# Gate matrices of a product-key expert layer: one float32r product of 256 columns a token, with the operand weighed on ScalarE

**Trace summary.** How to read it: one execution, slowest core, us unless ns; L and a number is a source line. 1 busy time by engine, 2 the same in 40 slices (tenths; PEclk the granted TensorE clock), 3 DMA queues, 4 the chain that set the end, 5 groups by cost and what they waited for, 6 DMA issues and landing times.

```text
span 2130.6 us, 28870 instructions
## 1 busy us (share of the span) xinstructions
PE 2110.1 (99%) x10536; PEld 1830.4 (86%) x10536; DVE 1444.4 (68%) x2711; ACT 853.4 (40%) x1295; POOL 1027.8 (48%) x574
## 2 busy tenths in 40 slices
PE   9999999999999999999999999999999999999999
PEld 7767888888777877899999999999998888888887
DVE  7973311110146995369998777778758899999997
ACT  5445422222353454343334444444433333333332
POOL 0303344444333434345567888888853444444441
PEclk9999999999999999999999999999999999999999
DMA  7202444444342222344347899998889999999996
GB/s 250 70 11 81 118 126 112 128 119 116 93 133 70 89 78 80 99 126 120 118 152 235 255 297 298 303 292 261 261 302 359 369 381 376 366 380 374 374 369 235
DMA packets 241656, 446.24 MB, mean 209 GB/s; under 512 B 102595, under 2 KB 152172, under 8 KB 241388
## 3 DMA queue, kind: packets, MB, share of 16 engines
q1 hardware_dynamic: 152992, 301.11, 42.5%
q0 software_dynamic: 55488, 134.83, 19.4%
q10 hardware_dynamic: 33036, 8.46, 1.9%
HBM read 401.38 MB, written 44.51 MB: 209 GB/s over the span
## 4 chain that ended last, share of the span: by engine, by line
PE 87%; DVE 5%; ACT 2%; DMA 1%; issue 1%; DVEq 0%; SPq 0%; ACTq 0%
PE bank L478 27%; PE bank L482 27%; PE bank L481 27%; PE bank L990 3%; PE bank L690 1%; DVE m L2146 1%; DMA wraw<-in_peer_u 1%; PE bank L962 1%; PE bank L678 1%; DVE xn L2147 0%; PE bank L899 0%; DVE isc L2147 0%; PE bank L530 0%; ACT sc L1369 0%; DVE vga L2185 0%
## 5 line engine op out<-in xcount | busy, mean ns | idle before, releaser
L1189 POOL TENSOR_TENSOR WL<-wraw,WH 128x1024 fp32r<-128x1024 f32 x172 | 439.9, 2560 | 695.3 <-ACT WH L1240 695.3
L1240 ACT ACTIVATE WH<-wraw 128x1024 fp32r<-128x1024 f32 x411 | 434.9, 1060 | 601.7 <-PE bank L478 472.7
L478 PE MATMUL bank<-XH,WH 128*128 128x384 f32 (+2 forms) x1840 | 663.9, 361 | 4.3 <-DVE WL L2465 3.5
L482 PE MATMUL bank<-XH,WL 128*128 128x384 f32 (+2 forms) x1840 | 653.1, 355 | 0.0
L481 PE MATMUL bank<-XL,WH 128*128 128x384 f32 (+2 forms) x1840 | 652.7, 355 | 0.0
L478 PEld LDWEIGHTS bank<-XH,WH 128*128 128x128 f32 x1840 | 346.7, 188 | 37.2 <-issue 5.3
L481 PEld LDWEIGHTS bank<-XL,WH 128*128 128x128 f32 x1840 | 346.7, 188 | 29.6 <-issue 1.0
L482 PEld LDWEIGHTS bank<-XH,WL 128*128 128x128 f32 x1840 | 346.1, 188 | 29.6
L2465 DVE TENSOR_TENSOR WL<-wraw,WH 128x1024 fp32r<-128x1024 f32 x239 | 292.0, 1222 | 81.5 <-ACT WH L1240 80.9
L478 PE MATMUL bank<-WH,GH 128*128 128x512 f32 x768 | 298.8, 389 | 0.0
L481 PE MATMUL bank<-WL,GH 128*128 128x512 f32 x768 | 298.8, 389 | 0.0
(11 more groups left out here) (324 smaller groups left out, 2552.3 us busy)
## 6 DMA issues: line engine op xcount, KB each, us to landing
wraw<-in_peer_u SPq DMA_DIRECT2D x128, 512.0 KB, 4.9
wraw<-in_peer_v SPq DMA_DIRECT2D x128, 512.0 KB, 7.1
activations<-ac SPq DMA_DIRECT2D x122, 192.0 KB, 3.9
ar<-activations SPq DMA_DIRECT2D x122, 192.0 KB, 4.8
gr<-gate_matrices SPq DMA_DIRECT2D x124, 128.0 KB, 6.1
wraw<-in_w_gate SPq DMA_DIRECT2D x22, 512.0 KB, 3.6
wraw<-in_w_up SPq DMA_DIRECT2D x22, 512.0 KB, 3.5
wraw<-in_w_down SPq DMA_DIRECT2D x22, 512.0 KB, 3.6
```

Of the source, the lines that this page charges most:

```text
L478: mm = pe.matmul(out, wh, xh, start=first, stop=False)
L482: return pe.matmul(out, wl, xh, start=False, stop=last)
L1189: pool.tensor_tensor(WL[:, u % NW, 0:m], wraw[:, u % NR, 0:m], WH[:, u % NW, 0:m].bitcast(F32), ALU.subtract).then_inc(s("w_lo"), 1)
L1240: act.activation(WH[:, u % NW, 0:k * n], wraw[:, u % NR, 0:k * n], ACT.Copy).then_inc(s("w_hi"), 1)
```

**Old kernel.**

- time, median of 3 runs: 2128.17 us (2127.6 to 2128.94)
- profiled execution, its own time: 2132.32 us
- span of its profile: 2130.6 us
- granted TensorE clock: 0.997
- busy share PE, PEld, DVE, ACT, POOL: 99%, 86%, 68%, 40%, 48%
- moved by DMA: 446.24 MB, mean 209 GB/s

**Computes.**

```python
expert = jnp.take_along_axis(cand_idx, pos, axis=-1)   # i * 128 + j
gate = jax.nn.softmax(best, axis=-1)
...
ub = u_tab[eb]                                          # rows of the experts
vb = v_tab[eb]
a = jax.nn.gelu(jnp.einsum('td,ted->te', xb, ub, preferred_element_type=jnp.float32))
return jnp.einsum('te,ted->td', (gb * a).astype(vb.dtype), vb)
```

**Patch.** Each token's product of two float32 matrices of 128 columns becomes one float32r product of 256 columns: the gates are split into a high part and a low remainder, and the moving operand holds the one-hots weighed by each. ScalarE weighs (eight activations of 128 columns a group, with the gate as scale) and copies the high half of the result to SBUF; VectorE adds the low half from PSUM into `Gs`, and no longer multiplies. A group takes two PSUM banks instead of one, and the ring of one-hots has two places instead of four.

```diff
-NQ = 4
+NQ = 2
...
-            hots = sb("hots", [P, NQ, 2, TOK4, P], F32, sc)
+            hots = sb("hots", [P, NQ, 2, TOK4, P], F32R, sc)
+            weighted = sb("weighted", [P, NQ, TOK4, 2, P], F32R, sc)
...
# TensorE, behind the up tile of slot x
                     for four in fours_of(x):
-                        out = take("gm", four)
-                        pe.wait_ge(s("hots_made"), four - FIRST_FOUR + 1)
                         q = four % NQ
-                        for r in range(TOK4):
-                            mm = pe.matmul(out[:, r * P:(r + 1) * P], hots[:, q, 1, r, :], hots[:, q, 0, r, :],
-                                           start=True, stop=True)
-                        full(mm, "gm", four)
+                        pe.wait_ge(s("hots_weighed"), four - FIRST_FOUR + 1)
+                        for pair in range(2):
+                            out = take("gm", four, pair)
+                            for r in range(2):
+                                both = weighted[:, q, 2 * pair + r, :, :].rearrange("p a n -> p (a n)")
+                                mm = pe.matmul(out[:, 2 * r * P:2 * (r + 1) * P], hots[:, q, 1, 2 * pair + r, :], both,
+                                               start=True, stop=True)
+                            full(mm, "gm", four, pair)
...
# ScalarE
                     activate(x)
...
+                    for four in fours_of(x + 1):
+                        weigh_hots(four)
                     for four in fours_of(x):
-                        copy_gates(four)
+                        copy_high(four)
+                    for four in fours_of(x - 1):
+                        store_gates(four)
                     activate_rows(x - FIRST_GATE_UP)
...
+            def weigh_hots(four):
+                act.wait_ge(s("hots_made"), four - FIRST_FOUR + 1)
+                for r in range(TOK4):
+                    tok, t = four * TOK4 + r, four * TOK4 // P
+                    for part, gate in enumerate((ghigh[:, tok:tok + 1], ijcol[:, t - 1, tok - t * P:tok - t * P + 1])):
+                        made = act.activation(weighted[:, four % NQ, r, part, :], hots[:, four % NQ, 0, r, :].bitcast(F32),
+                                              ACT.Copy, scale=gate)
+                made.then_inc(s("hots_weighed"), 1)
+
+            def copy_high(four):
+                for pair in range(2):
+                    if four >= FIRST_FOUR + 2:
+                        wait_read(act, ("gm", four - 2, pair))
+                    elif pair == 0:
+                        act.wait_ge(s("x_nat_made"), 1)
+                    parts = wait_full(act, ("gm", four, pair))[:, :].rearrange("p (t a i) -> p t a i", t=2, a=2)
+                    act.activation(high_part[:, four % 2, 2 * pair:2 * pair + 2, :], parts[:, :, 0, :], ACT.Copy).then_inc(
+                        s("high_copied"), 1)
...
-                act.activation(Gs[:, tt % 2, :, at:at + TOK4].rearrange("p i t -> p t i"),
-                               src[:, :].rearrange("p (t i) -> p t i", t=TOK4), ACT.Copy).then_inc(frees(("gm", four)), 1)
...
# VectorE
                     for four in fours_of(x):
                         if four >= FIRST_FOUR + NQ:
-                            wait_full(dve, ("gm", four - NQ))
+                            wait_full(dve, ("gm", four - NQ, 1))
                         q, tok = four % NQ, slice(four * TOK4, (four + 1) * TOK4)
...
-                        dve.tensor_tensor(hots[:, q, 0, :, :], hots[:, q, 0, :, :],
-                                          gcol[:, tok].unsqueeze(2).to_broadcast([P, TOK4, P]), ALU.mult).then_inc(
-                                              s("hots_made"), 1)
...
+                def add_gates(four):
...
+                    for pair in range(2):
+                        dve.wait_ge(s("high_copied"), 2 * (four - FIRST_FOUR) + pair + 1)
+                        parts = bank_of(("gm", four, pair))[:, :].rearrange("p (t a i) -> p i t a", t=2, a=2)
+                        dve.tensor_tensor(Gs[:, tt % 2, :, at + 2 * pair:at + 2 * pair + 2],
+                                          high_part[:, four % 2, 2 * pair:2 * pair + 2, :].rearrange("p t i -> p i t"),
+                                          parts[:, :, :, 1], ALU.add).then_inc(frees(("gm", four, pair)), 1)
...
                     low(unit_at[("u", x)] + 2)
+                    for four in fours_of(x - 1):
+                        add_gates(four)
                     if x == NEXP - 1:
                         low_weighed(0)
                     use_rows(x - FIRST_GATE_UP)
```

More of the change, by code:

```diff
@@ L417, in block_pair_kernel @@
             bsum = sb("bsum", [P, NT * PH], F32, sc)
-        ijcol, gcol = sq, rt
+        ijcol, ghigh = sq, rt
         iota16 = iota128[:, 0:SEL]
@@ L430, in block_pair_kernel @@
             Gs = sb("Gs", [P, 2, NEXP, GTOK], F32, sc)
-            hots = sb("hots", [P, NQ, 2, TOK4, P], F32, sc)
+            hots = sb("hots", [P, NQ, 2, TOK4, P], F32R, sc)
+            weighted = sb("weighted", [P, NQ, TOK4, 2, P], F32R, sc)
         gathered = y[:, :, :].rearrange("p (r a) n -> p r (a n)", r=NGATHER)
         gain_row = xn[:, :, :].rearrange("p a n -> p (a n)")
+        high_part = xn[:, :, :].rearrange("p a n -> p (a n)")[:, 0:2 * TOK4 * P].rearrange("p (f t i) -> p f t i", f=2, t=TOK4)
         gate_cells = gd.rearrange("x p (t a) -> (x p t) a", a=1)
@@ L1145, in _ @@
                             for four in range(NFOUR - NQ, NFOUR):
-                                wait_full(sp, ("gm", four))
+                                wait_full(sp, ("gm", four, 1))
                         if x >= LOAD_AT and (x - LOAD_AT) % 2 == 0:
@@ L1217, in _ @@
                     for four in range(NFOUR - NQ, NFOUR):
-                        wait_full(pool, ("gm", four))
+                        wait_full(pool, ("gm", four, 1))
                     for tt in range(TSCAT // GTOK, NGT - NGSTAY):
@@ L1694, in up_and_gates @@
                             act.activation(ijcol[:, 1, tok], src[:, P:2 * P], ACT.Copy)
-                            act.activation(gcol[:, tok], src[:, 2 * P:3 * P], ACT.Copy).then_inc(frees(("sel", t)), 1)
+                            act.activation(ghigh[:, tok].bitcast(F32R), src[:, 2 * P:3 * P], ACT.Copy).then_inc(
+                                s("gates_high"), 1)
                     activate(x)
@@ L1703, in up_and_gates @@
                         act.activation(flat, flat, ACT.Exp).then_inc(s("gate_exps"), 1)
+                    for four in fours_of(x + 1):
+                        weigh_hots(four)
                     for four in fours_of(x):
-                        copy_gates(four)
+                        copy_high(four)
+                    for four in fours_of(x - 1):
+                        store_gates(four)
                     activate_rows(x - FIRST_GATE_UP)
-            def copy_gates(four):
+            def weigh_hots(four):
[6 more added lines that the diff above has]
+                made.then_inc(s("hots_weighed"), 1)
@@ L1709, in copy_gates, with store_gates @@
+            def store_gates(four):
                 per = GTOK // TOK4
                 tt, at = four // per, four % per * TOK4
-                if at == 0 and tt >= TSCAT // GTOK + 2:
-                    act.wait_ge(s(f"g_out{tt - 2}"), 16)
-                src = wait_full(act, ("gm", four))
-                act.activation(Gs[:, tt % 2, :, at:at + TOK4].rearrange("p i t -> p t i"),
-                               src[:, :].rearrange("p (t i) -> p t i", t=TOK4), ACT.Copy).then_inc(frees(("gm", four)), 1)
@@ L1716, in copy_gates @@
                 if at + TOK4 == GTOK and tt < NGT - NGSTAY:
                     for n in range(tt * per, (tt + 1) * per):
-                        wait_read(act, ("gm", n))
+                        for pair in range(2):
+                            wait_read(act, ("gm", n, pair))
                     act.dma_start(gd.rearrange("i j t -> j i t")[:, :, tt * GTOK:(tt + 1) * GTOK], Gs[:, tt % 2, :, :]).then_inc(s(f"g_out{tt}"), 16)
@@ L2501, in hots_of @@
-                        dve.tensor_tensor(hots[:, q, 0, :, :], hots[:, q, 0, :, :],
-                                          gcol[:, tok].unsqueeze(2).to_broadcast([P, TOK4, P]), ALU.mult).then_inc(
-                                              s("hots_made"), 1)
+                        dve.tensor_tensor(hots[:, q, :, :, :],
+                                          iota128[:, :].unsqueeze(1).unsqueeze(1).to_broadcast([P, 2, TOK4, P]),
+                                          ijcol[:, :, tok].unsqueeze(3).to_broadcast([P, 2, TOK4, P]),
+                                          ALU.is_equal).then_inc(s("hots_made"), 1)
@@ new lines, in add_gates @@
+                def add_gates(four):
+                    per = GTOK // TOK4
+                    tt, at = four // per, four % per * TOK4
+                    if at == 0 and tt >= TSCAT // GTOK + 2:
+                        dve.wait_ge(s(f"g_out{tt - 2}"), 16)
```

(10 more changed lines are left out.)

**After the run.** The kernel needs nearly the same time, 0.48% more.

The changed kernel took 2142.45 us (median of 7 runs, 2134.18 to 2145.38), the kernel before 2128.63 us beside it. The ratio on record is 1.0048, 95% interval 1.0034 to 1.0062 (the two medians by themselves give 1.0065): slower, by 10 us or a little more. The profiled execution took 2142.67 us, its span is 2140.7 us.

The account below looks back on a forecast made before the run. TensorE seemed the bound, its 27.5 us saving alone giving 2101 us, but GpSimd sets VectorE's pace, leaving 3 to 5 us of lead; with some give in GpSimd, 9 us gain was likeliest: 2119 us, range 2100 to 2132.

Parts of the forecast that it names:

- The new product saves 27.5 us of TensorE: Gate stage, 64 groups of four tokens: a group falls from 0.89 to about 0.46 us on TensorE; alone giving 2101 us.
- GpSimd is full and sets VectorE's pace, so TensorE soon meets it: Gate stage, 1150 to 1560 us: GpSimd's work and issue gaps fill 412 of 410 us; VectorE paced at 4.8 us a row.
- With GpSimd's work unchanged there are 3 to 5 us to win: Gate stage: the lead of one-hots over product is nearly all there is to win, 3 to 5 us.
- Replacing the multiplication by adds may free or burden GpSimd by some us; its operations vary and may give way a little; 9 us gain: Gate stage: VectorE's 0.69 us multiplication a group becomes PSUM adds of about the same sum; likeliest gain 9 us.
- The named way to slower: Gate stage: ScalarE's weighing and longer VectorE rows cost 13 us against 5 won, 2136 us; slower had chance 0.18.
- a lead of 1.9 us: Gate stage, one group before the change: one-hots ready at 1301.7 us, product began at 1303.6 us.
- 86 late rows: Gate stage: VectorE's gathered rows, each 0.15 us longer, come late and together cost 13 us.

**Why the prediction was wrong.**

The main cause: while the gate matrices are made, GpSimd's run of 128 scatters and 86 gathers is as full as TensorE, so TensorE's saving could hardly shorten it; and that run itself became longer, 434.6 us instead of 419.2 in the profiled executions, because its instructions started more often inside VectorE instructions that work in SBUF only (134 starts instead of 105), and were held until those ended. With VectorE's low halves and one-hots cut in halves, and nothing else, the changed kernel went from 1.0048 to 0.9972 of the time before, and the run fell to 412.0 us.

- "The new product saves 27.5 us of TensorE": right. With the scatters left out of both kernels, so that GpSimd is no limit, the changed one takes 0.9873 and the old one 0.9999 of the time before, 27 us apart.
- "GpSimd is full and sets VectorE's pace, so TensorE soon meets it": right. With the old kernel's product made cheaper and nothing else, the time fell by 4 us only (ratio 0.9981). Nor was GpSimd the only limit: the old kernel without scatters stayed at 0.9999.
- "With GpSimd's work unchanged there are 3 to 5 us to win": right in size, by those 4 us of the cheaper product alone. But the change did not leave GpSimd's time unchanged.
- "Replacing the multiplication by adds may free or burden GpSimd by some us; its operations vary and may give way a little; 9 us gain": this is the step that failed. The durations were taken as elastic, when each had a cause that could be read in the trace before: the rest of the VectorE instruction at the start. They gave way in the wrong direction, a scatter from 1.91 to 2.00 us in the stage, 14.7 us over the whole run of issues. VectorE's work hardly changed in sum (0.76 us of adds for 0.70 us of multiplication a group), but its arrangement did. Starts that fell into a low half rose from 35 to 65. That the arrangement matters, and not only the amount, is shown for the time: with the adds moved between one-hots and low half the same instructions gave a ratio of 1.0016 instead of 1.0048. That this gain came through fewer held starts is not shown, since the one execution with a trace was the longest of twelve. Why the new order catches more starts was argued only: one-hots and low half now stand back to back, without the short multiplication between them.
- The named way to slower, "weighing puts 1.4 us of ScalarE inside a lead of 1.9 us, and VectorE's rows become 0.15 us longer, 86 late rows", came near the time (2136 us) by a mechanism that the runs do not bear out: luck. The weighing takes 2.46 us, not 1.4. But with one activation of 1.06 us in place of the eight, the kernel stayed at 1.0052. TensorE's 26 us of waits for weighed one-hots are the lapsed saving, not its cause: a faster ScalarE only waits longer for VectorE, which waits for GpSimd's gathers. And the 0.15 us belong to 64 groups, not to 86 rows; with more VectorE work still, in halves, the kernel was faster than before.

**What to carry to other kernels.**

An engine that is 100% busy need not be the only one at its limit: look for another whose busy time and issue gaps also fill the stage, and price a saving by the lead between the two. Where GpSimd issues DMA at the limit, look at the length and the order of VectorE's SBUF-only instructions, and not only at their sum: here instructions of 1.22 us cut into two of 0.69 us lowered what GpSimd lost to them from 82.7 to 60.1 us, though VectorE had more to do. A wait that appears on the relieved engine may be nothing but the saving, waiting elsewhere; shorten the link that it names and see whether the time moves.

**What the runs showed of the hardware.**

A GpSimd indirect DMA instruction (1.56 us for a scatter of 128 elements, 1.00 us for a gather of 128 rows, undisturbed) that starts while VectorE runs an instruction on SBUF alone took longer by the rest of that instruction less 0.12 us (median; 134 starts in the changed kernel, 0.60 us on the mean). VectorE instructions that began after GpSimd's start did not lengthen it (at most 0.03 us in 37 cases). Adds that read PSUM held none of nine starts in the changed kernel, nor any of 11 with VectorE's instructions in halves and 13 with the adds moved (at most 0.05 us). Together this came to 68.0 us of 419.2 before and 82.7 of 434.6 after the change.
